# Second norm's tiles turned by a transposing DMA into H, in place of TensorE turns and ScalarE copies

## The chip, the cores and the metric

One Trainium2 chip, all 8 of its cores running the same program, each on its own share of the batch. The time of a run is that of the slowest core, in device microseconds (us); several runs are summed up by their median. Five engines of each core work side by side and wait for each other through semaphores: TensorE (PE; its weight loads are PEld), VectorE (DVE), ScalarE (ACT), GpSimd (POOL) and SyncE (SP), which here only issues DMAs.

## The reference: what is computed

One layer of a decoder on 2048 prompt tokens and 16 x 8 sample tokens for each core (2176 tokens, 17 tiles of 128), model width 1024. Cut to what matters:

```python
h = rmsnorm(x, norm1_g)
z = h @ w_in                      # zx, zg, zp of 512 each
xc = causal_dwconv(zx)            # 4 taps
hl = rg_lru(xc, ...)              # gates, decay, scan over time
mixed = concat(hl * gelu(zg), pool_mixer(zp))
x = x + mixed @ w_out
h2 = rmsnorm(x, norm2_g)          # the second norm
u = h2 @ ffn_up                   # 6144 wide
gate, val = split(causal_dwconv(u))   # 3 taps
x = x + (gelu(gate) * val) @ ffn_down
y = rmsnorm(x, final_g)
```

## The kernel before

**Phase A**, the mixer, goes over the tokens in five segments, k = 0 to 4, of 512, 448, 448, 448 and 320 tokens. For each, TensorE multiplies the first norm's turned tiles in H by w_in (`w_in_mm`, L787: four products zx, four zp, four zg), VectorE does the four-tap convolution straight from PSUM (`taps`, L1216, 12 instructions), GpSimd makes the pooling sums (`half_sums`, L618) and the final product (`mix`, L590), ScalarE the gates (tanh, exp, sqrt, each with a table load), and VectorE the scan (L1268). The w_out product of segment k-1 (`w_out_mm`, L836, one call per tile) runs in segment k.

**The second norm** goes tile by tile, tiles `o` = `O_OF[k-1]` of segment k-1, in segment k: `x1_add` (DVE, L1194) adds the residual into `xb[j % 3]`; `n2_sq` (ACT) squares it into `xn2[j % 2]` for the row sums; `rstd2` (POOL, L553 and L555) makes the factor; `n2_xn` (DVE, L1199) writes the normed bf16 tile into `xn2[j % 2]`. Then `n2_turn` (PE, L773) turns it in eight 128 x 128 blocks into one PSUM bank, and `n2_out` (ACT) copies the bank into `H[:, :, tile_col(j)]`, 128 x 1024. The last two tiles of a segment (`left_of`) are turned in the next segment, the last three of all among the first products of phase B.

**Phase B**, the FFN: `up_mm(pr, si)` multiplies H by a pair of column blocks of ffn_up (L850 for si = 0, L856 for si = 1, 2), with VectorE taps (`up_taps`, `up_first`, L1347), ScalarE evacuation (`up_id`) and gelu, GpSimd gate product (L642). `up_mm` with si = 0 needs tiles 0 to 3 of the second norm, si = 1 tiles to 10, si = 2 all 17. The order is `UP_ORDER`: (0,1), (1,1), (0,0), (1,0), (0,2), (1,2), and then by pairs. Then follow 17 tiles of the down product (L934) and the last norm. TensorE's queue around the boundary, with tiles by their numbers 0 to 16, is: w_out 11, 12, 13, turn 11, up(0,1), turn 12, up(1,1), turn 13, w_out 14, w_out 15, up(0,0), turn 14, w_out 16, turn 15, up(1,0), turn 16, up(0,2), ... ScalarE's and VectorE's follow it: up_id of (0,1), n2_out 12 in its middle, first half of (1,1), n2_out 13, gelu of (0,1), second half of (1,1), square 14, gelu of (1,1), square 15, up_id of (0,0), n2_out 14, square 16; and taps of (0,1) and (1,1), x1_add 14 and 15, n2_xn 14, up_first(0), x1_add 16, n2_xn 15 and 16, up_first(1).

**Every engine's order is fixed by hand.** Each `for` of the blocks is that engine's program order; a wait stops all behind it.

**The ring of PSUM banks.** The eight banks are handed out in a ring in TensorE's own order; `use_bank` takes one, `use_two` an aligned pair (and skips one bank if need be). The user of number n waits for what frees number n - 8 (`wait_bank`). So each turn of the second norm takes a number, and shifts who waits for whom. Freed by: zx by the third tap on it (`v_tap`), zp by ScalarE's copy, gates by tanh, w_out by `x1_add`, up by the last tap (`v_ut`).

**SP's queue** is also in a fixed order. In segment k it issues, for each tile j of `O_OF[k-1]`:

```python
spill_x1(j)                 # waits v_x1 >= j+1
if j + 3 < NTILES:
    load_xb(j + 3)          # waits for the spill, and v_n2xn >= j+1
```

All lines of ScalarE's `act` helper carry L955 in the profile; the second norm's copy is there `ACT ... sb_H<-ps`, as is the first norm's (17 of each).

Of the kernel before, what the change touches and what calls it, by code (L numbers as in the profile page):

```python
# [28 lines left out]
NTILES = NTOK // 128  # L29
# [53 lines left out]
class Eng:  # L83
# [14 lines left out]
    "in_vecs", "in_ident", "in_g1", "in_g2", "in_gf", "in_stlc", "in_sth", "in_stpool", "in_stffn", "in_wa", "in_wx", "in_pw",  # L98
    "in_win0", "in_win1", "in_win2", "in_win3", "in_wout", "in_xa0", "in_xa1", "in_xa2", "in_xa3", "in_xb0", "in_xb1", "in_xb2",
    "in_up0", "in_up1", "in_wda", "in_wdb", "in_wdc0", "in_wdc1", "in_wdc2", "in_wdc3", "in_wdc4", "in_r0", "in_r1", "in_r2",  # L100
    "out_x0", "out_x1", "out_x2", "out_y0", "out_y1", "out_state", "out_ffn",

    "pe_n1", "pe_win", "pe_gate", "pe_pool", "pe_wout", "pe_n2", "pe_up", "pe_down",

    "a_lam", "a_n1sq", "a_h1T", "a_cid", "a_olc", "a_zp", "a_gz", "a_pout", "a_tanh", "a_exp", "a_sqrt", "a_n2sq", "a_h2T",
    "a_uid", "a_ge", "a_ysq",

    "v_zero", "v_der", "v_pw", "v_n1xn", "v_zxs", "v_tap", "v_stap", "v_fixs", "v_fix", "v_xcb", "v_f1", "v_f", "v_fs", "v_scan",
# [6 lines left out]
def build_program():  # L115
# [78 lines left out]
    def number_n1(j):  # L194
        use_bank(("n1", j), "a_h1T", j + 1)

    def number_n2(j):
        use_bank(("n2", j), "a_h2T", j + 1)

    def number_wout(j):  # L200
        use_two(("wout", j), "v_x1", j + 1)

# [37 lines left out]
    for k in range(NSEG):  # L240
        n1 = N1_OF[k + 1] if k + 1 < NSEG else ()
        o = O_OF[k - 1] if k > 0 else ()
        left = left_of(k)
        number_zx(k)
        for j in left[:1]:
            number_n2(j)
        number_zp(k, P_ORD[:2])
        for j in left[1:]:
            number_n2(j)
        if k > 0:  # L250
            for j in n1[:1]:
# [24 lines left out]
        for j in o[1:3]:  # L276
            number_wout(j)
        for j in o[:1]:
            number_n2(j)
        if len(o) == 4:  # L280
            number_wout(o[3])
            number_n2(o[1])
    left, o = left_of(NSEG), O_OF[NSEG - 1]
    number_up(0, 1)
    number_n2(left[0])
    number_up(1, 1)
    number_n2(left[1])
    number_wout(o[0])
    number_wout(o[1])
    number_up(0, 0)  # L290
    number_n2(o[0])
    number_wout(o[2])
    number_n2(o[1])
    number_up(1, 0)
    number_n2(o[2])
    for pr, si in UP_ORDER[4:]:
        number_up(pr, si)
    for j in range(NTILES):
# [3 lines left out]
    with es:  # L302
# [146 lines left out]
        with nc.Block() as block:  # L449
            @block.sync  # L450
            def _(e):
                q = Eng(e)

                def load_xa(j):
                    if j >= 4:
                        q.wait_ge(s["v_n1xn"], j - 3)
                    e.dma_start(out=xa[:, j % 4, :], in_=x_rows(j)).then_inc(s["in_xa%d" % (j % 4)], 16)
# [7 lines left out]
                def spill_x1(j):  # L465
                    q.wait_ge(s["v_x1"], j + 1)
                    e.dma_start(out=x1_d[128 * j:128 * j + 128, :], in_=xb[j % 3]).then_inc(s["out_x%d" % (j % 3)], 16)

                load_xa(0)
                e.dma_start(out=vecs[:, :], in_=vecs_d[:, :]).then_inc(s["in_vecs"], 16)  # L470
                load_xa(1)
# [15 lines left out]
                for k in range(NSEG + 1):  # L487
                    if k + 2 < NSEG:
                        for j in N1_OF[k + 2]:
                            load_xa(j)  # L490
                    if k == NSEG - 1:

                        q.wait_ge(s["v_n1xn"], NTILES)
                        q.wait_ge(s["pe_n1"], NTILES)
                        e.dma_start(out=hc.rearrange("p a b c -> p (a b c)"), in_=stffn_d[:, :]).then_inc(s["in_stffn"], 16)
                    if k > 0:
                        for j in O_OF[k - 1]:
                            spill_x1(j)
                            if j + 3 < NTILES:
                                load_xb(j + 3)  # L500
                q.wait_ge(s["p_olc"], 4)
# [33 lines left out]
            def _(e):  # L535
# [109 lines left out]
                for k in range(NSEG):  # L645
# [31 lines left out]
                        rstd2(j)  # L677
                    if k == 2:

                        q.wait_ge(s["a_h2T"], S_TILE)  # L680
                        q.wait_ge(s["pe_win"], 16)
                        e.tensor_copy(out=H[:, :, C_REST - 2:C_REST], in_=H[:, :, P0 - 2:P0]).then_inc(s["p_gap"], 1)
                    if k + 2 < NSEG:
# [45 lines left out]
            def _(e):  # L729
# [12 lines left out]
                def bank(key):  # L742
                    n = bank_no[key]
                    if n == filled[0] + 1 and freed_by[filled[0]] is None:
                        filled[0] += 1
                    assert n == filled[0], (key, n, filled[0])
                    filled[0] += 1
                    wait_bank(n)
                    return bank_of(key)
# [16 lines left out]
                        ins = e.transpose(out=bk[:, kc * 128:(kc + 1) * 128], in_=xn1[j % 2][:, kc * 128:(kc + 1) * 128], identity=ident[:, :])  # L766
                    ins.then_inc(s["pe_n1"], 1)

                def n2_turn(j):
                    bk = bank(("n2", j)).bitcast(BF16)  # L770
                    q.wait_ge(s["v_n2xn"], j + 1)
                    for kc in range(8):
                        ins = e.transpose(out=bk[:, kc * 128:(kc + 1) * 128], in_=xn2[j % 2][:, kc * 128:(kc + 1) * 128], identity=ident[:, :])  # L773
                    ins.then_inc(s["pe_n2"], 1)

                def w_in_mm(k, i):

                    h = seg_hist(k) if i < 4 else 0
# [61 lines left out]
                def up_mm(pr, si):  # L840
                    u, st = up_no(pr, si), pr // 2
                    q.wait_ge(s["in_up%d" % (st % 2)], 32 * (st // 2 + 1))
                    q.wait_ge(s["a_h2T"], (S_TILE + 1, 11, NTILES)[si])
                    q.wait_ge(s["p_gap"], 2)
                    for gv in range(2):
                        wt = upb[st % 2][:, gv, :, (pr % 2) * 128:(pr % 2) * 128 + 128]
# [15 lines left out]
                for k in range(NSEG):  # L862
# [2 lines left out]
                    left = left_of(k)  # L865
                    for i in range(4):
                        w_in_mm(k, i)
                    for j in left[:1]:
                        n2_turn(j)
                    for c in P_ORD[:2]:  # L870
                        w_in_mm(k, 4 + c)
                    for j in left[1:]:
                        n2_turn(j)
                    if k > 0:
                        for j in n1[:1]:
                            n1_turn(j)
# [27 lines left out]
                            n1_turn(j)  # L904
                    for j in o[1:3]:
                        w_out_mm(k - 1, j)
                    for j in o[:1]:
                        n2_turn(j)
                    if len(o) == 4:
                        w_out_mm(k - 1, o[3])  # L910
                        n2_turn(o[1])

                left, o = left_of(NSEG), O_OF[NSEG - 1]
                up_mm(0, 1)
                n2_turn(left[0])
                up_mm(1, 1)
                n2_turn(left[1])
                w_out_mm(NSEG - 1, o[0])
                w_out_mm(NSEG - 1, o[1])
                up_mm(0, 0)  # L920
                n2_turn(o[0])
                w_out_mm(NSEG - 1, o[2])
                n2_turn(o[1])
                up_mm(1, 0)
                n2_turn(o[2])
                for pr, si in UP_ORDER[4:]:
                    up_mm(pr, si)

# [22 lines left out]
            def _(e):  # L951
# [21 lines left out]
                def n2_sq(j):  # L973
                    q.wait_ge(s["v_x1"], j + 1)
                    if j >= 2:
                        q.wait_ge(s["pe_n2"], j - 1)
                    act(xn2[j % 2], xb[j % 3], AF.Square, scale=1.0 / 32.0, accum_out=stat(1, j, 0)).then_inc(s["a_n2sq"], 1)

                def n2_out(j):
                    q.wait_ge(s["pe_n2"], j + 1)  # L980
                    bk = bank_of(("n2", j)).bitcast(BF16).rearrange("p (k n) -> p k n", k=8)
                    act(H[:, :, tile_col(j):tile_col(j) + 128], bk, AF.Copy).then_inc(s["a_h2T"], 1)

                def conv_id(k, c):
                    L, h = seg_len(k), seg_hist(k)
# [86 lines left out]
                for k in range(NSEG):  # L1072
# [2 lines left out]
                    left = left_of(k)  # L1075
                    for c in range(4):
                        conv_id(k, c)
                    for j in left[:1]:
                        n2_out(j)
                    for c in P_ORD[:2]:  # L1080
                        zp_out(k, c)
                    for j in left[1:]:
                        n2_out(j)
                    if k > 0:
                        for j in n1[:1]:
                            n1_out(j)
# [37 lines left out]
                    root(k)  # L1124
                    for j in o[1:2]:
                        n2_sq(j)
                    for j in o[:1]:
                        n2_out(j)
                    for j in o[2:3]:
                        n2_sq(j)  # L1130
                    if len(o) == 4:
                        n2_out(o[1])
                        n2_sq(o[3])
                    if k + 2 < NSEG:
                        for j in N1_OF[k + 2][:2]:
# [2 lines left out]
                left, o = left_of(NSEG), O_OF[NSEG - 1]  # L1138
                q.wait_ge(s["p_hc"], 4)
                up_id(0, 1, 0)  # L1140
                n2_out(left[0])
                up_id(0, 1, 1)
                up_id(1, 1, 0)
                n2_out(left[1])
                up_gelu(0, 1)
                up_id(1, 1, 1)
                n2_sq(o[0])
# [1 line left out]
                n2_sq(o[1])  # L1149
                up_id(0, 0, 0)  # L1150
                up_id(0, 0, 1)
                n2_out(o[0])
                n2_sq(o[2])
                n2_out(o[1])
                up_gelu(0, 0)
                up_id(1, 0, 0)
                up_id(1, 0, 1)
                n2_out(o[2])
# [326 lines left out]
```

## Time and profile before

| what | value |
|---|---|
| time, median of 3 runs (lowest to highest) | 846.7 us (846.25 to 847.12) |
| the profiled execution | 845.54 us |
| its span on the slowest core, 7 | 843.9 us |
| spans of the 8 cores | 841.1 to 843.9 us |
| PE busy | 742.4 us, 88% of the span |
| DVE, ACT, POOL busy | 501.3, 394.7, 305.1 us |
| DMA moved | 74.34 MB, mean 88 GB/s |

The span runs from the first to the last instruction; the profiled execution's own time is 1.6 us more. Busy times are sums of instructions, and say little of what sets the end: for that one reads the chain of waits, which follows the last instruction back to what released it, and the timeline of each engine, where the bracket behind a row tells how long the engine stood idle before it and who ended that. The times in rows are us from the span's start.

### The profile page before, as it was taken

How to read it: one execution, taken by the hardware profiler on the slowest of the kernel's cores; microseconds unless marked ns; L12 is line 12 of the kernel's file. 1: busy time of each engine (PE TensorE's matmuls, PEld its weight loads, DVE VectorE, ACT ScalarE, POOL GpSimd, SP SyncE). 2: the span in 40 equal slices, each digit the busy share in tenths (PEclk: the TensorE clock that was granted, in tenths of full speed). 3: DMA queues.
4: the chain of work that ended last, by engine and by line, in shares of the span. 5: the costliest groups of instructions: out<-in, count | busy, mean ns of one | idle time of the engine just before them, and what ended most of it. 6: DMA issues, size and time to landing. Idle time of an engine off the chain costs nothing.

```text
span 843.9 us, 11937 instructions; the slowest of 8 cores (841.1 to 843.9 us)
## 1 busy us (share of the span) xinstructions
PE 742.4 (88%) x3898; PEld 376.9 (45%) x3898; DVE 501.3 (59%) x760; ACT 394.7 (47%) x643; POOL 305.1 (36%) x316
## 2 busy tenths in 40 slices
PE   1786488595977888999999999999999999999996
PEld 1243244243444444555555555555555444444442
DVE  3464828649283766888788888878888314222222
ACT  4269186584855645555565555555555211111111
POOL 6054523627247522445344344434443401000000
PEclk9899699798997999999999999999999999999998
DMA  9993115213059422651463344134303955333331
GB/s 188 167 253 115 50 51 150 76 32 119 26 150 155 134 75 57 76 64 21 67 75 31 46 50 52 12 39 51 40 11 51 180 115 169 108 106 105 104 101 50
DMA packets 49757, 74.34 MB, mean 88 GB/s; under 512 B 4256, under 2 KB 34336, under 8 KB 49696
## 3 DMA queue, kind: packets, MB, share of 16 engines
q0 software_dynamic: 35728, 24.42, 23.3%
q1 hardware_dynamic: 13968, 49.17, 19.1%
q8 instruction: 32, 0.52, 0.3%
q14 instruction: 29, 0.24, 0.1%
HBM read 78.66 MB, written 19.32 MB: 116 GB/s over the span
## 4 chain that ended last, share of the span: by engine, by line
PE 74%; DVE 6%; issue 6%; ACT 6%; DMA 4%; POOL 3%; DVEq 0%; POOLq 0%; ACTq 0%; SPq 0%
PE ps L856 31%; PE ps L934 21%; PE ps L850 9%; PE ps L787 7%; ACT sb_arena L955 3%; DMA sb_arena<-w_in 3%; DVE sb_arena L1268 2%; ACT L955 2%; PE ps L836 2%; POOL sb_stats L555 1%; PE ps L816 1%; PE ps L766 1%; DVE sb_arena L1199 1%; DVE sb_arena L1216 1%; PE ps L798 1%
## 5 line engine op out<-in xcount | busy, mean ns | idle before, releaser
L1347 DVE SCALAR_TENSOR_TENSOR sb_arena<-ps,sb_vecs,sb_arena 128x832 f32<-128x832 f32 (+4 forms) x384 | 284.9, 773 | 72.9 <-ACT sb_arena L955 62.9
L856 PE MATMUL ps<-sb_H,sb_xa 128*128 128x418 bf16 (+1 forms) x1536 | 276.6, 341 | 3.9 <-DVE sb_arena L1347 2.2
L955 ACT ACTIVATE sb_arena<-ps,sb_vecs 128x832 f32<-128x832 f32 (+6 forms) x184 | 161.6, 892 | 166.3 <-PE ps L856 137.9
L856 PEld LDWEIGHTS ps<-sb_H,sb_xa 128*128 128x128 bf16 x1536 | 150.5, 98 | 126.8 <-issue 5.8
L642 POOL TENSOR_TENSOR sb_arena<-sb_arena 128x832 bf16<-128x832 f32 (+1 forms) x72 | 124.2, 1724 | 208.0 <-ACT sb_arena L955 177.9
L955 ACT ACTIVATE sb_arena<-sb_arena 128x832 f32<-128x832 f32 (+5 forms) x126 | 102.9, 831 | 184.5 <-DVE sb_arena L1402 157.2
L787 PE MATMUL ps<-sb_H,sb_arena 128*128 128x448 bf16 (+4 forms) x480 | 106.8, 386 | 17.6 <-DVE sb_arena L1216 6.1
L553 POOL TENSOR_SCALAR sb_stats<-sb_stats 128x1 f32<-128x1 f32 x51 | 16.6, 326 | 232.8 <-ACT sb_arena L955 231.8
L850 PE MATMUL ps<-sb_H,sb_xa 128*128 128x512 bf16 x384 | 86.8, 379 | 0.0
L787 PEld LDWEIGHTS ps<-sb_H,sb_arena 128*128 128x128 bf16 x480 | 50.3, 107 | 69.5 <-issue 36.8
L934 PE MATMUL ps<-sb_arena 128*128 128x512 bf16 x340 | 78.9, 379 | 0.0
L934 PE MATMUL ps<-sb_H,sb_arena 128*128 128x512 bf16 x340 | 77.8, 379 | 0.0
L1402 DVE TENSOR_TENSOR sb_arena<-ps,sb_arena 128x1024 f32<-128x1024 f32 x17 | 20.8, 1223 | 92.6 <-PE ps L934 92.6
L766 PE MATMUL ps<-sb_ident,sb_arena 128*128 128x128 bf16 x136 | 14.1, 268 | 57.2 <-DVE sb_arena L1188 36.1
L955 ACT ACTIVATE sb_arena<-ps 128x2 f32<-128x2 f32 (+9 forms) x152 | 39.6, 278 | 38.5 <-PE ps L787 38.5
L850 PEld LDWEIGHTS ps<-sb_H,sb_xa 128*128 128x128 bf16 x384 | 37.5, 98 | 43.4 <-issue 0.3
L955 ACT ACTIVATE sb_H<-ps 128x1024 bf16<-128x1024 bf16 x34 | 34.9, 1029 | 46.3 <-PE ps L766 33.6
L934 PEld LDWEIGHTS ps<-sb_H,sb_arena 128*128 128x128 bf16 x340 | 33.3, 98 | 40.1
L934 PEld LDWEIGHTS ps<-sb_arena 128*128 128x128 bf16 x340 | 33.3, 98 | 40.0
L1405 DVE SCALAR_TENSOR_TENSOR sb_arena<-sb_arena,sb_stats,sb_xa 128x1024 f32<-128x1024 f32 x17 | 21.8, 1284 | 42.7 <-POOL sb_stats L555 42.7
L1194 DVE TENSOR_TENSOR sb_arena<-ps,sb_arena 128x1024 f32<-128x1024 f32 x17 | 20.7, 1222 | 37.8 <-PE ps L836 37.7
L1188 DVE SCALAR_TENSOR_TENSOR sb_arena<-sb_xa,sb_stats,sb_arena 128x1024 bf16<-128x1024 f32 x17 | 24.4, 1440 | 28.1 <-POOL sb_stats L555 24.7
(86 smaller groups left out, 613.9 us busy)
## 6 DMA issues: line engine op xcount, KB each, us to landing
sb_xa<-ffn_up POOLq DMA_DIRECT2D x24, 512.0 KB, 11.4
x1s<-sb_arena SPq DMA_DIRECT2D x17, 512.0 KB, 5.6
sb_arena<-x1s SPq DMA_DIRECT2D x17, 512.0 KB, 5.4
y<-sb_arena SPq DMA_DIRECT2D x17, 512.0 KB, 3.8
sb_xa<-xp SPq DMA_DIRECT2D x16, 512.0 KB, 9.1
sb_arena<-xp SPq DMA_DIRECT2D x16, 512.0 KB, 5.0
sb_arena<-ffn_down POOLq DMA_DIRECT2D x5, 512.0 KB, 15.4
sb_arena<-w_in POOLq DMA_DIRECT2D x2, 1024.0 KB, 29.7
```

The source lines that it names most:

```text
L642: e.tensor_tensor(out=actT[:, pr, c0:c0 + L], in0=acc_u[u % NACC][:, 0, 0:L], in1=acc_u[u % NACC][:, 1, 0:L], op=ALU.mult).then_inc(s["p_g ...
L766: ins = e.transpose(out=bk[:, kc * 128:(kc + 1) * 128], in_=xn1[j % 2][:, kc * 128:(kc + 1) * 128], identity=ident[:, :])
L787: ins = e.matmul(bk[:, 0:L + h], lhsT=w_in_bf[:, kc, m * 128:(m + 1) * 128], rhs=H[:, kc, col - h:col + L], start=(kc == 0), stop=(kc == 7))
L850: ins = e.matmul(bk, lhsT=wt[:, kc, :], rhs=H[:, kc, 0:512], start=(kc == 0), stop=(kc == 7))
L856: ins = e.matmul(bk[:, SLOT_AT + n0 * i:SLOT_AT + n0 * i + UP_N[i]], lhsT=wt[:, kc, :], rhs=H[:, kc, c0 + n0 * i:c0 + n0 * i + UP_N[i]], s ...
L934: ins = e.matmul(bk[:, half * 512:half * 512 + 512], lhsT=actT[:, c, j * 128:(j + 1) * 128], rhs=wd_of(c, half), start=(c == 0), stop=(c = ...
L955: return e.activation(out=out, in_=in_, func=func, **kw)
L1188: e.scalar_tensor_tensor(out=xn1[j % 2], in0=xa[:, j % 4, :], scalar=stat(0, j, 2), in1=g1r, op0=ALU.mult, op1=ALU.mult).then_inc(s["v_n1x ...
L1194: e.tensor_tensor(out=xb[j % 3], in0=two_of(("wout", j))[:, :], in1=xb[j % 3], op=ALU.add).then_inc(s["v_x1"], 1)
L1347: e.scalar_tensor_tensor(out=o_, in0=i_, scalar=vcol(V_FCW, a * 48 + ch), in1=o_, op0=ALU.mult, op1=ALU.add).then_inc(s["v_ut"], 1)
L1402: e.tensor_tensor(out=xr[j % 3], in0=two_of(("down", j))[:, :], in1=xr[j % 3], op=ALU.add).then_inc(s["v_yadd"], 1)
L1405: e.scalar_tensor_tensor(out=yb[j % 2], in0=xr[j % 3], scalar=stat(2, j, 2), in1=gfr, op0=ALU.mult, op1=ALU.mult).then_inc(s["v_yst"], 1)
```

## The change

A tile of the second norm is no longer turned by TensorE nor copied by ScalarE. SP issues one transposing DMA per tile, which reads `xn2[j % 2]` (128 x 1024 bf16, 256 KB) and writes `H[:, :, tile_col(j) : +128]`. It stands in SP's queue behind the spill of the tile and ahead of the load of tile j + 3, and waits for `n2_xn(j)`. What waited for `a_h2T` or `pe_n2` waits for two new semaphores, `h2T0` and `h2T1` (even and odd tiles, 16 per DMA): the square that overwrites `xn2` two tiles on, the up products, and GpSimd's small copy at k = 2. The turns' numbers in the ring of banks fall away.

```diff
@@ ring of banks
-    def number_n2(j):
-        use_bank(("n2", j), "a_h2T", j + 1)
...
         number_zx(k)
-        for j in left[:1]:
-            number_n2(j)
         number_zp(k, P_ORD[:2])
-        for j in left[1:]:
-            number_n2(j)
...
@@ SyncE
+                def turn_n2(j):
+
+                    q.wait_ge(s["v_n2xn"], j + 1)
+                    e.dma_start_transpose(out=H[:, :, tile_col(j):tile_col(j) + 128], in_=xn2[j % 2]).then_inc(s["h2T%d" % (j % 2)], 16)
+
...
                             spill_x1(j)
+                            turn_n2(j)
                             if j + 3 < NTILES:
                                 load_xb(j + 3)
@@ GpSimd
-                        q.wait_ge(s["a_h2T"], S_TILE)
+                        q.wait_ge(s["h2T%d" % ((S_TILE - 1) % 2)], 16 * ((S_TILE + 1) // 2))
@@ TensorE
-                def n2_turn(j):
-                    bk = bank(("n2", j)).bitcast(BF16)
-                    q.wait_ge(s["v_n2xn"], j + 1)
-                    for kc in range(8):
-                        ins = e.transpose(out=bk[:, kc * 128:(kc + 1) * 128], in_=xn2[j % 2][:, kc * 128:(kc + 1) * 128], identity=ident[:, :])
-                    ins.then_inc(s["pe_n2"], 1)
...
-                    q.wait_ge(s["a_h2T"], (S_TILE + 1, 11, NTILES)[si])
+                    done = (S_TILE + 1, 11, NTILES)[si]
+                    q.wait_ge(s["h2T0"], 16 * ((done + 1) // 2))
+                    q.wait_ge(s["h2T1"], 16 * (done // 2))
...
                 up_mm(0, 1)
-                n2_turn(left[0])
                 up_mm(1, 1)
-                n2_turn(left[1])
                 w_out_mm(NSEG - 1, o[0])
                 w_out_mm(NSEG - 1, o[1])
                 up_mm(0, 0)
-                n2_turn(o[0])
                 w_out_mm(NSEG - 1, o[2])
-                n2_turn(o[1])
                 up_mm(1, 0)
-                n2_turn(o[2])
@@ ScalarE
                     if j >= 2:
-                        q.wait_ge(s["pe_n2"], j - 1)
+                        q.wait_ge(s["h2T%d" % (j % 2)], 16 * (j // 2))
                     act(xn2[j % 2], xb[j % 3], AF.Square, scale=1.0 / 32.0, accum_out=stat(1, j, 0)).then_inc(s["a_n2sq"], 1)
-
-                def n2_out(j):
-                    q.wait_ge(s["pe_n2"], j + 1)
-                    bk = bank_of(("n2", j)).bitcast(BF16).rearrange("p (k n) -> p k n", k=8)
-                    act(H[:, :, tile_col(j):tile_col(j) + 128], bk, AF.Copy).then_inc(s["a_h2T"], 1)
...
                 up_id(0, 1, 0)
-                n2_out(left[0])
                 up_id(0, 1, 1)
                 up_id(1, 1, 0)
-                n2_out(left[1])
                 up_gelu(0, 1)
                 up_id(1, 1, 1)
                 n2_sq(o[0])
```

## Rows read from the trace of the kernel before

**Rows 1.** The page: PE's busy tenths in 40 slices of 21.1 us.

```profile
PE   1786488595977888999999999999999999999996
```

**Rows 2.** PE's timeline, phase B's beginning: start, us, instruction, idle before.

```profile
323.94 11.44 PE L856 MATMUL ps<-sb_H,sb_xa 128*128 128x418 bf16 x64 [1.68 <-ACT sb_H L955]
```

**Rows 3.** The turns' line: instructions, ns min/median/max, first and last start.

```profile
L773 PE MATMUL ps<-sb_ident,sb_arena x136: 216/219/314, 129.5 to 322.0; 128*128 128x128 bf16 x136
```

**Rows 4.** DVE's timeline: the twelve taps of segments 1, 2, 3.

```profile
95.19 7.18 DVE L1216 SCALAR_TENSOR_TENSOR sb_arena<-ps,sb_vecs,sb_arena 128x448 f32<-128x448 f32 x12
...
149.27 7.18 DVE L1216 SCALAR_TENSOR_TENSOR sb_arena<-ps,sb_vecs,sb_arena 128x448 f32<-128x448 f32 x12
...
201.70 7.18 DVE L1216 SCALAR_TENSOR_TENSOR sb_arena<-ps,sb_vecs,sb_arena 128x448 f32<-128x448 f32 x12
```

**Rows 5.** ACT's timeline: table loads ahead of the gates of segments 1, 2, 3.

```profile
108.80 1.28 ACT L955 ACT_TABLE_LOAD   x1
...
166.27 1.28 ACT L955 ACT_TABLE_LOAD   x1
...
216.01 1.28 ACT L955 ACT_TABLE_LOAD   x1
```

**Rows 6.** PE's timeline: segment 2 after its bank wait, and segment 3's zp.

```profile
154.93 1.01 PE L766 MATMUL ps<-sb_ident,sb_arena 128*128 128x128 bf16 x8 [9.12 <-DVE sb_arena L1216]
155.74 4.77 PE L787 MATMUL ps<-sb_H,sb_arena 128*128 128x448 bf16 x16
...
194.46 3.19 PE L787 MATMUL ps<-sb_H,sb_arena 128*128 128x448 bf16 x16
```

**Rows 7.** POOL's timeline: the pooling sums of segment 3.

```profile
205.45 7.60 POOL L618 TENSOR_TENSOR sb_arena<-sb_arena 128x462 f32<-128x462 bf16 x6 [0.33 <-POOL sb_arena L659]
```

**Rows 8.** DVE's timeline: norms of tiles 1 and 4.

```profile
133.73 1.27 DVE L1199 SCALAR_TENSOR_TENSOR sb_arena<-sb_arena,sb_stats 128x1024 bf16<-128x1024 f32 x1
...
185.39 1.27 DVE L1199 SCALAR_TENSOR_TENSOR sb_arena<-sb_arena,sb_stats 128x1024 bf16<-128x1024 f32 x1
```

**Rows 9.** ACT's timeline: squares of tiles 3 and 6.

```profile
141.29 1.06 ACT L955 ACTIVATE sb_arena<-sb_arena 128x1024 bf16<-128x1024 f32 x1 [4.42 <-DVE sb_arena L1194]
...
191.82 1.06 ACT L955 ACTIVATE sb_arena<-sb_arena 128x1024 bf16<-128x1024 f32 x1 [2.65 <-DVE sb_arena L1194]
```

**Rows 10.** Timeline of all engines, from phase A's end into phase B.

```profile
283.02 5.80 PE L856 MATMUL ps<-sb_H,sb_xa 128*128 128x418 bf16 x32
...
291.86 6.62 DVE L1347 SCALAR_TENSOR_TENSOR sb_arena<-ps,sb_vecs,sb_arena 128x832 f32<-128x832 f32 x6
...
294.27 4.58 PE L856 MATMUL ps<-sb_H,sb_xa 128*128 128x418 bf16 x16 [2.18 <-DVE sb_arena L1347]
...
299.47 1.02 ACT L955 ACTIVATE sb_H<-ps 128x1024 bf16<-128x1024 bf16 x1 [6.24 <-PE ps L773]
...
303.74 2.27 DVE L1347 SCALAR_TENSOR_TENSOR sb_arena<-ps,sb_vecs,sb_arena 128x832 f32<-128x832 f32 x2 [5.26 <-ACT sb_arena L955]
...
311.06 2.37 DVE L1347 SCALAR_TENSOR_TENSOR sb_arena<-ps,sb_vecs,sb_arena 128x383 f32<-128x383 f32 x6 [0.19 <-ACT sb_arena L955]
...
315.19 1.23 DVE L1194 TENSOR_TENSOR sb_arena<-ps,sb_arena 128x1024 f32<-128x1024 f32 x1 [0.70 <-PE ps L836]
...
318.19 3.62 PE L850 MATMUL ps<-sb_H,sb_xa 128*128 128x512 bf16 x16
...
318.85 1.28 DVE L1199 SCALAR_TENSOR_TENSOR sb_arena<-sb_arena,sb_stats 128x1024 bf16<-128x1024 f32 x1 [1.25 <-POOL sb_stats L555]
```

**Rows 11.** DMA issues: out<-in, queue, count, KB each, median us to landing.

```profile
x1s<-sb_arena SPq DMA_DIRECT2D x17, 512.0 KB, 5.6
...
y<-sb_arena SPq DMA_DIRECT2D x17, 512.0 KB, 3.8
...
o_h<-sb_arena SPq DMA_DIRECT2D x1, 34.0 KB, 4.5
```

**Rows 12.** DMA queues of the whole span: packets, MB, share of 16 engines.

```profile
q0 software_dynamic: 35728, 24.42, 23.3%
```

More of the change, by code:

```diff
@@ L100 @@
     "in_up0", "in_up1", "in_wda", "in_wdb", "in_wdc0", "in_wdc1", "in_wdc2", "in_wdc3", "in_wdc4", "in_r0", "in_r1", "in_r2",
-    "out_x0", "out_x1", "out_x2", "out_y0", "out_y1", "out_state", "out_ffn",
-    "pe_n1", "pe_win", "pe_gate", "pe_pool", "pe_wout", "pe_n2", "pe_up", "pe_down",
-    "a_lam", "a_n1sq", "a_h1T", "a_cid", "a_olc", "a_zp", "a_gz", "a_pout", "a_tanh", "a_exp", "a_sqrt", "a_n2sq", "a_h2T",
[1 row of a table added]
+    "pe_n1", "pe_win", "pe_gate", "pe_pool", "pe_wout", "pe_up", "pe_down",
+    "a_lam", "a_n1sq", "a_h1T", "a_cid", "a_olc", "a_zp", "a_gz", "a_pout", "a_tanh", "a_exp", "a_sqrt", "a_n2sq",
     "a_uid", "a_ge", "a_ysq",
@@ L277, in build_program @@
             number_wout(j)
-        for j in o[:1]:
-            number_n2(j)
         if len(o) == 4:
             number_wout(o[3])
-            number_n2(o[1])
     left, o = left_of(NSEG), O_OF[NSEG - 1]
     number_up(0, 1)
-    number_n2(left[0])
     number_up(1, 1)
-    number_n2(left[1])
     number_wout(o[0])
@@ L290, in build_program @@
     number_up(0, 0)
-    number_n2(o[0])
     number_wout(o[2])
-    number_n2(o[1])
     number_up(1, 0)
-    number_n2(o[2])
     for pr, si in UP_ORDER[4:]:
@@ L867, in _ @@
                         w_in_mm(k, i)
-                    for j in left[:1]:
-                        n2_turn(j)
                     for c in P_ORD[:2]:
                         w_in_mm(k, 4 + c)
-                    for j in left[1:]:
-                        n2_turn(j)
                     if k > 0:
@@ L906, in _ @@
                         w_out_mm(k - 1, j)
-                    for j in o[:1]:
-                        n2_turn(j)
                     if len(o) == 4:
                         w_out_mm(k - 1, o[3])
-                        n2_turn(o[1])
                 left, o = left_of(NSEG), O_OF[NSEG - 1]
                 up_mm(0, 1)
-                n2_turn(left[0])
                 up_mm(1, 1)
-                n2_turn(left[1])
                 w_out_mm(NSEG - 1, o[0])
@@ L1077, in _ @@
                         conv_id(k, c)
-                    for j in left[:1]:
-                        n2_out(j)
                     for c in P_ORD[:2]:
                         zp_out(k, c)
-                    for j in left[1:]:
-                        n2_out(j)
                     if k > 0:
@@ L1126, in _ @@
                         n2_sq(j)
-                    for j in o[:1]:
-                        n2_out(j)
                     for j in o[2:3]:
@@ L1131, in _ @@
                     if len(o) == 4:
-                        n2_out(o[1])
                         n2_sq(o[3])
@@ L1151, in _ @@
                 up_id(0, 0, 1)
-                n2_out(o[0])
                 n2_sq(o[2])
-                n2_out(o[1])
                 up_gelu(0, 0)
@@ L1157, in _ @@
                 up_id(1, 0, 1)
-                n2_out(o[2])
                 before = (1, 0)
```

1 line of the change is left out of this document (removed), and 1 row of the table SEM_NAMES.

## The prediction

> **What bounds the kernel now.** I read the page first. Its slices of PE [rows 1] show two halves: up to about the fifteenth slice (some 320 us) TensorE has gaps, behind it there are none until the end. PE's timeline at the border shows where phase B begins: the first product that needs all 17 tiles starts at 323.94, after a wait for ScalarE's last copy into H [rows 2]. From there on TensorE is the bound and the change touches nothing of it, so the question is by how much the 323.94 moves. Next I read the turns themselves: 136 instructions, the first at 129.5, the last at 322.0 [rows 3]. Eight of them hold PE some 0.44 us between their neighbours' starts, 7.5 us over 17 tiles, and a copy holds ACT 1.02 us [rows 10], 17.4 us in all. Neither sum is the gain: in phase A PE and ACT mostly wait, so I went through the engines' timelines segment by segment and asked which wait ends last.
>
> The order of a segment is: DVE's twelve taps start [rows 4]; the ninth frees PSUM banks for PE; ACT's copies and the pool products follow, then a table load and the gates [rows 5], w_out, DVE's adds and scans, and the squares and factors that end with the next segment's taps. DVE, ACT and POOL hand this chain on; PE's turns are on it only where they hold up something else.
>
> **The removed ring numbers.** Counting the ring of banks in both orders: in segment 2 before, PE's first-norm turn takes number 79 and waits for the ninth tap (number 71). Behind it stand two zp products. That is the wait of 9.12 us, after which 8 turns and 16 matmuls take 1.01 and 4.77 [rows 6]. Without the two second-norm turns ahead of it, that turn and the first of the two zp products need banks that x1_add has freed, so they run early, and only 8 matmuls and one turn stand behind the taps. Segment 1 has no left-over turns and is already so ordered. It is the measure: from the taps' start to the table load it takes 108.80 - 95.19 = 13.6 us, segment 2 166.27 - 149.27 = 17.0 and segment 3 216.01 - 201.70 = 14.3 [rows 4, 5]. Segment 2 has one more square of 1.04 (of a length with [rows 9]) in between, so it gains 17.0 - 13.6 - 1.0 = 2.4 us. Segment 3 has one square less than segment 1, but the pooling sums of POOL end at 205.45 + 7.60 = 213.05 [rows 7], and two pool products, ACT's last two copies and the wait between them come behind that, some 2 us: a table load at 215.0, a gain of 1.0. In segment 4 the same sums are later still than PE, and I book nothing. Segment 0 and 1 have nothing to gain. The turns of 0.44 us at the ends of segments are covered by DVE, which is busy from its scans to the last norm; booked at nothing (7.5 us if that cover were gone).
>
> **The border.** Before, PE runs up(0,1) from 283.02 for 5.8 us; the second half of up(1,1) waits for a bank and starts at 294.27; ACT's copy of tile 13 (299.47) holds the evacuation of that half, and DVE stands idle 5.26 until 303.74 [rows 10]. In the new ring both ups find banks that the adds have freed, and no copy stands in ACT's queue. So: up(0,1) 282.6 to 288.4, up(1,1) to 294.2, w_out 14 and 15 of 3.5 each to 301.2, up(0,0) to 304.7, w_out 16 to 308.1, up(1,0) to 311.6 (each 16 matmuls of 512, as the 3.62 row). DVE's eight taps run without the gap: 291.86 + 6.62 + 2.27 - 0.1 = 300.6. x1_add 14 starts there; from an add to its norm takes 318.85 - 315.19 = 3.7, the norm 1.3: tile 14 is normed at 305.5. up_first(0) takes 315.19 - 0.70 - 311.06 = 3.4 [rows 10] and begins when ACT, behind two squares and a gelu, has evacuated it, about 306.4: to 309.9. x1_add 16 then, its norm 3.7 later at 313.6, ended at 314.9. Before, that norm ended at 318.85 + 1.28 = 320.1: the tile is ready 5.2 us sooner. There the copy's place is taken by a DMA.
>
> **The transposing DMA.** No row shows one. It moves 256 KB from SBUF to SBUF on SP's queue. The rows nearest are SP's own: 3.8 us to landing for 512 KB out to y, 5.6 for the spills of 512 KB, 4.5 even for 34 KB [rows 11]. So size hardly counts there; if turning costs nothing more, it lands in 3.8 to 5.6. I take D = 4.5. The upper bound, if it is cut finely: 1024 rows of 128 elements as packets of the kind that q0 moves, 23.3% x 16 x 843.9 us / 35,728 = 88 ns each [rows 12], over 16 engines 5.6 us, and the 4.5 of a small one on top: 10.1. The lower bound is 3.8. I take the plain value since a hardware queue that moves half a megabyte in 3.8 us has room for this. The Trainium skill speaks for it, in "DMA: Bandwidth & Descriptors", section "Latency and other measured facts": 261 GB/s for transposing DMAs, an estimated 1.0 us for a tile, and with the 2.0 us of fixed cost that the page's section on the anatomy of a DMA gives, 3.0; by it the sum would be 1.5 us lower. No row here can confirm it.
>
> At the border up(0,2) can start at 314.9 + 4.5 + 0.1 = 319.5, 4.4 sooner than 323.94. PE has then been idle since 311.6, some 8 us. After 9.12 us of idleness its 16 matmuls took 4.77, while warm ones of the same shape took 3.19 [rows 6]: the lower granted clock costs 1.6. Net 2.8 us.
>
> Who waits for the DMA otherwise: the square of tile j overwrites the buffer that the turn of j - 2 reads. Tile 4's norm ends at 186.66, square 6 starts at 191.82: 5.2 us of room. Tile 1's ends at 135.00, square 3 starts at 141.29: 6.3 [rows 8, 9]; segment 3 repeats segment 1. Both squares are on the chain (their row sums feed POOL, whose factors feed the taps), so what D has over the room is paid at once. At 4.5: nothing. On SP's queue the turn adds an issue ahead of load j + 3 and the next spill; the load already waited for the same norm, and its tile is added at least 10 us later. GpSimd's copy at k = 2 needs tile 2, turned 50 us before. The up products need their tiles long after they land, except up(0,2).
>
> **Sum.** 2.4 + 1.0 + 2.8 = 6.2 us off the profiled execution's 845.54: 839.3. The median stands 1.2 above that execution: 840.5. With D from 3.8 to 5.6 it is 839.8 to 842.0; without the two ring gains 843.9. The likeliest case's own range is 838.5 to 844.
>
> **Rivals.**
> - *A slow turn* (slower; 0.22). D is near its upper bound. In segments 1, 2 and 3 the squares wait 3.8, 4.9 and 3.8; at the border square 16 waits for the turn of 14 (305.5 + 10.1 against 311.1: 4.5) and the last turn is 5.6 longer: 22.6 against the 6.2 gained, so 863. At D = 8 it is 1.7 + 2.8 + 1.7 + 2.4 + 3.5 = 12.1, and 852.6. It decides from D = 6.8 on, where the waits are 0.5, 1.6, 0.5, 1.2 and 2.3. For it: 2-byte elements scattered over 128 partitions resemble no row; against: the rows of the same queue. The Trainium skill states a rule for it: "VectorE: DVE Perf Modes", section "The three transpose paths", gives 1309 ns for a 128 x 128 bf16 turn by DMA and 390 ns by TensorE; eight in a row would be an estimated 10.5 us. The trace has 0.22 us for each of TensorE's [rows 3], and nothing for the DMA.
> - *A middling turn* (D of 5.6 to 7; 0.11): the squares' waits eat the gain, 842 to 847.
> - *The ring gains don't come* (0.07), since POOL's sums or ACT's queue set the table load in segment 2 too: 843.9, still faster.
> - *Turns in series that never catch up*, including SP's queue held for each (0.03). From the first norm's end at 128.7, 17 turns of T end at 128.7 + 17 T, past 323.9 from T = 11.5 on; at T = 20, twice the upper bound, phase B starts 145 us late: 990.
> - The forecast keeps 0.57.
>
> What this measurement can tell from no change is 0.2%, 1.7 us. Faster by more: 0.57 + 0.07 + 0.05 of the middling = 0.69. Within: 0.06. Slower: 0.25. The range takes in the middling case and the slow one up to D = 8: 838 to 854.
>
> **What would show it.** The landing time of the transposing DMA in the table of issues is the first thing to read. Then: the table loads of segments 2 and 3 at 14.6 and 13.3 us from their taps; DVE's eight taps at the border without a gap; up(0,2) at about 316 (3.4 us of ring gain and 4.4 of the border sooner than 323.94), after an idle PE of 8 us and with a low granted clock in its first matmuls. Wrong if ACT's squares wait for a DMA in segments 1 to 3, if PE waits longer than 9 us at the border, or if loads of xb come late.

## The result, and the profile after

| | us, median (lowest to highest) | ratio to before, 95% interval |
|---|---|---|
| before | 846.48 (844.57 to 847.12) | 1 |
| after | 840.63 (839.53 to 840.96) | 0.9928 (0.9912 to 0.9944) |
| after, measured again beside the experiments | 839.53 (837.88 to 841.12) | 0.9929 (0.991 to 0.9947) |

The change makes the kernel 0.7% faster, some 6 us. The forecast was 840.5. In some executions one half of the chip's cores ran at a lower granted clock and took some per cent longer; the medians and ratios here and below are of the others. The profiled execution took 839.53 us; its slowest core is core 0 (838.0 us), where before it was core 7. The cores start the segments at times that differ by a few us, so rows of both cores are used below, and stretches are compared rather than points in time.

First the DMA that no row before could price. These lines are of the kernel after, core 0: the transposing DMA's own line (ns that it holds SP's queue, min/median/max), and the us from its issue to its landing.

```profile
L457 SPq DMA_TRANSPOSE sb_H<-sb_arena x17: 1232/1244/2219, 128.5 to 312.7; - x17
...
DMA to landing us min/median/max: 3.1/4.6/6.6
```

It lands in 4.6 us in the median (4.5 was taken), and it holds SP's queue 1.24 us, where most plain DMAs of that queue hold it 0.33 to 0.54.

Next the segments, on DVE's and ACT's timelines of core 0, as [rows 4, 5]: the twelve taps of segments 2, 3 and 4, and the table loads ahead of the gates of segments 2 and 3.

```profile
148.98 7.18 DVE L1173 SCALAR_TENSOR_TENSOR sb_arena<-ps,sb_vecs,sb_arena 128x448 f32<-128x448 f32 x12
...
198.96 7.18 DVE L1173 SCALAR_TENSOR_TENSOR sb_arena<-ps,sb_vecs,sb_arena 128x448 f32<-128x448 f32 x12
...
247.17 5.58 DVE L1173 SCALAR_TENSOR_TENSOR sb_arena<-ps,sb_vecs,sb_arena 128x320 f32<-128x320 f32 x12
```

```profile
163.84 1.28 ACT L929 ACT_TABLE_LOAD   x1
...
212.51 1.28 ACT L929 ACT_TABLE_LOAD   x1
```

From taps to table load: 163.84 - 148.98 = 14.86 us in segment 2 (17.0 before), 13.55 in segment 3 (14.31 before). On PE's timeline one sees why; the rows answer to [rows 6].

```profile
146.60 1.01 PE L757 MATMUL ps<-sb_ident,sb_arena 128*128 128x128 bf16 x8 [4.66 <-DVE sb_arena L1145]
...
154.53 3.15 PE L771 MATMUL ps<-sb_H,sb_arena 128*128 128x448 bf16 x8 [3.94 <-DVE sb_arena L1173]
```

The first norm's turn no longer waits for the taps: it runs 8 us ahead of the matmuls that do, and 8 matmuls and one turn, in place of two turns and 16 matmuls, come behind the wait. From the taps of segment 2 to those of segment 4 core 0 took 101.2 us before (147.01 to 248.19) and takes 98.2 now (148.98 to 247.17).

The cores are not alike here. Over the same stretch core 7 gained 3.2 us (101.4 to 98.2), cores 0 and 1 3.0 and 3.2, core 2 2.8, and cores 3 to 6 4.4 to 4.9. The difference lies in segment 2's zg product, 32 matmuls behind the table load: core 7 before (7.90 us on every core), core 3 and core 0 after.

```profile
168.89 7.90 PE L787 MATMUL ps<-sb_H,sb_arena 128*128 128x448 bf16 x32
```

```profile
165.19 6.22 PE L771 MATMUL ps<-sb_H,sb_arena 128*128 128x448 bf16 x32
```

```profile
166.83 7.22 PE L771 MATMUL ps<-sb_H,sb_arena 128*128 128x448 bf16 x32
```

In the 6 to 8 us of these matmuls the granted clock was 0.79 of the full 2.4 GHz before (169 to 177), 1.00 on core 3 after (165 to 171.3), and 0.82 on core 0 (166 to 174). PE's wait for the taps had fallen from 9.1 to 3.9 us; whether that is what raised the clock, no run tells.

Then the border, as [rows 2, 10], on PE's and DVE's timelines of core 0.

```profile
279.00 11.44 PE L842 MATMUL ps<-sb_H,sb_xa 128*128 128x418 bf16 x64
...
316.14 12.86 PE L842 MATMUL ps<-sb_H,sb_xa 128*128 128x418 bf16 x64 [6.72 <-DMA sb_H<-sb_arena]
```

```profile
289.47 8.80 DVE L1304 SCALAR_TENSOR_TENSOR sb_arena<-ps,sb_vecs,sb_arena 128x832 f32<-128x832 f32 x8
298.19 2.34 DVE L1151 TENSOR_TENSOR sb_arena<-ps,sb_arena 128x1024 f32<-128x1024 f32 x2
...
310.43 2.21 DVE L1156 SCALAR_TENSOR_TENSOR sb_arena<-sb_arena,sb_stats 128x1024 bf16<-128x1024 f32 x1 [1.31 <-POOL sb_stats L546]
```

up(0,1) and up(1,1) run as one block of 64 matmuls; DVE's eight taps have no gap; tile 16 is normed at 312.64, and 3.5 us later phase B begins, 7.8 us sooner than core 7's 323.94 before. Core 0's own row of before is this:

```profile
321.49 11.44 PE L856 MATMUL ps<-sb_H,sb_xa 128*128 128x418 bf16 x64 [1.68 <-ACT sb_H L955]
```

So core 0 itself begins phase B 5.4 us sooner; it had come to the taps of segment 2 2.0 us later than before. PE was idle for 6.72 us, and its first 64 matmuls take 12.86, against 11.44 in the block of 279.00: the lower granted clock costs 1.4 here, 2.1 on core 7, where the block takes 13.50, and up to 2.7 on core 4 (14.15):

```profile
314.18 13.50 PE L842 MATMUL ps<-sb_H,sb_xa 128*128 128x418 bf16 x64 [6.69 <-DMA sb_H<-sb_arena]
```

The granted clock stands in the table by stretches (core 0; behind the busy times PEclk, DMA share and GB/s): 0.89 of the full 2.4 GHz over the 14 us from 316, so part of the time at 1.2, where the first 14 us of phase B before had 1.00 on core 7.

```profile
316.00:330.00 14.00, 13.86 (x70) 7.30 (x71) 6.50 (x6) 5.53 (x9) 2.85 (x2) 0.89 0.20 38
```

On core 7, whose taps of segment 1 start within 1.0 us of those before, phase B begins 9.8 us sooner and the span is 836.2 in place of 843.9: 0.9 from the earlier start, 3.2 in the segments, 5.7 from the taps of segment 4 (250.62 before, 246.57 after) to up(0,2), less 2.1 for the clock.

One wait was not expected. Core 0 of the kernel after, GpSimd's waits (us in total, times, longest), and DVE's norm of tile 11:

```profile
POOL sb_arena L623 <- DMA sb_arena<-stffn: 8.2, 1, 8.2
```

```profile
278.14 1.28 DVE L1156 SCALAR_TENSOR_TENSOR sb_arena<-sb_arena,sb_stats 128x1024 bf16<-128x1024 f32 x1 [1.09 <-POOL sb_stats L546]
```

GpSimd waits for the load of the FFN's state, and its factor for the norm comes 1.09 us late by it. In both kernels GpSimd issues its own loads of ffn_up 3.2 us after the taps of segment 4. SP issued the state's load 2.5 us (core 0) and 3.2 us (core 7) after these taps before the change; behind the turns it issues it 6.2 us after them on core 0 and 4.3 on core 7, behind GpSimd's. So it lands in 14.3 us on core 0 (5.6 before) and in 11.7 on core 7 (7.5 before).

### The profile page after: what moved, and what is told of

Same layout as the page of the kernel before. It is cut to its first block, busy times and chain, and to the rows that moved or that the text cites. A ratio compares the mean times of both kernels' runs of the same rounds, so it can differ in the third digit from the quotient of the medians.

```text
span 838.0 us, 11638 instructions; the slowest of 8 cores (832.6 to 838.0 us)
## 1 busy us (share of the span) xinstructions
PE 735.5 (88%) x3762; PEld 369.8 (44%) x3762; DVE 500.9 (60%) x760; ACT 378.1 (45%) x626; POOL 303.6 (36%) x316
## 4 chain that ended last, share of the span: by engine, by line
PE 70%; DMA 8%; issue 7%; DVE 6%; ACT 5%; POOL 4%; DVEq 0%; POOLq 0%; ACTq 0%; SPq 0%
PE ps L842 31%; PE ps L908 18%; PE ps L836 9%; PE ps L771 6%; DMA sb_arena<-w_in 4%; ACT sb_arena L929 3%; DMA sb_H<-ffn_down 3%; PE ps L820 2%; DVE sb_arena L1225 2%; ACT L929 1%; POOL sb_stats L546 1%; PE ps L800 1%; DVE sb_arena L1173 1%; PE ps L782 1%; POOL sb_arena L609 1%
## 5 line engine op out<-in xcount | busy, mean ns | idle before, releaser
L771 PE MATMUL ps<-sb_H,sb_arena 128*128 128x448 bf16 (+4 forms) x480 | 104.4, 380 | 25.4 <-DVE sb_arena L1173 10.8
L546 POOL TENSOR_TENSOR sb_stats<-sb_stats,sb_mhalf 128x1 f32<-128x1 f32 x51 | 35.4, 694 | 7.6
```

The costliest lines, as they stand in the source:

```text
L546: e.tensor_tensor(out=stat(kind, j, 2), in0=stat(kind, j, 1), in1=mhalf[:, :], op=ALU.pow).then_inc(s[name], 1)
L771: ins = e.matmul(bk[:, 0:L + h], lhsT=w_in_bf[:, kc, m * 128:(m + 1) * 128], rhs=H[:, kc, col - h:col + L], start=(kc == 0), stop=(kc == 7))
```

## The experiments

All ratios are to the kernel before, measured on the same chip; differences between two kernels are taken from their ratios.

**The old ring with the new DMAs.** Two kernels keep the numbers of the turns as blanks, the second in the segments alone.

```diff
+    def skip_bank():
+        freed_by.append(None)
...
         number_zx(k)
+        for j in left[:1]:
+            skip_bank()
         number_zp(k, P_ORD[:2])
+        for j in left[1:]:
+            skip_bank()
...
     number_up(0, 1)
+    skip_bank()
     number_up(1, 1)
+    skip_bank()
...
-                    if n == filled[0] + 1 and freed_by[filled[0]] is None:
+                    while filled[0] < n and freed_by[filled[0]] is None:
                         filled[0] += 1
```

(and likewise behind w_out of the first tile and of the fourth, and at the border's other three turns; the number eight behind a blank waits for the bank's last real user). What was expected of the first, of the second, and of the changed kernel run beside them:

> The changed kernel, but each removed turn still uses up its number in the ring of PSUM banks, with no work behind it. Theory 1 (the ring numbers are the gain in the segments and half of the gain at the border): segments 2 and 3 reach their gates' table load 2.1 and 0.8 us later again, and at the border the second half of up(1,1) waits for a bank again; together some 5 us slower than the changed kernel, within 1 us of before. Theory 2 (the removed work of TensorE and ScalarE is the gain, 7.5 and 17.4 us of busy time): no slower than the changed kernel, 5.9 us faster than before.

> As the old ring, but only in the segments; the border keeps the new numbers. Theory 1: 2.9 us slower than the changed kernel, about 3 us faster than before, with the border as in the changed kernel. Theory 2: as the changed kernel, 5.9 us faster than before.

> The changed kernel again, beside the others of this call. All theories: the ratio of the first measurement, 0.993 of before, some 5.9 us faster; transposing DMAs land in about 4.6 us in the median.

The first took 846.49 us, ratio 1.0012 (0.9997 to 1.0026); the second 842.35, ratio 0.996 (0.9946 to 0.9974); the changed kernel again 0.9929. So with the ring's numbers as they were, taking eight matmuls and a copy per tile off TensorE and ScalarE, and putting a DMA in their place, gives nothing in all. The numbers in the segments are worth about 2.6 us (0.996 against 0.9929; 2.9 expected), those at the border about 4.4 (1.0012 against 0.996), together 7.0 where some 5 were expected. PE's timeline of the first kernel, core 3, shows the old waits back, without any turn of the second norm in the queue:

```profile
155.39 1.01 PE L772 MATMUL ps<-sb_ident,sb_arena 128*128 128x128 bf16 x8 [8.78 <-DVE sb_arena L1188]
...
294.62 4.66 PE L857 MATMUL ps<-sb_H,sb_xa 128*128 128x418 bf16 x16 [3.16 <-DVE sb_arena L1319]
...
322.67 13.25 PE L857 MATMUL ps<-sb_H,sb_xa 128*128 128x418 bf16 x64 [6.12 <-DMA sb_H<-sb_arena]
```

The nothing is a sum of two things. From the taps of segment 4 to up(0,2) core 3 takes 71.7 us here (250.95 to 322.67), where before it took 73.3: without the copies in ScalarE's queue DVE idles 1.7 us ahead of its last two taps of 832 columns, not 5.26. But PE now stands idle 6.1 us for the DMA, and its next 64 matmuls take 13.25 in place of 11.44. In the segments the stretches from taps to taps are those of before (52.3 and 48.9 on core 3, 51.0 to 52.4 and 48.9 to 50.6 over the cores), so there the removed work itself gives nothing. What this pair does not tell is whether other numbers, with the turns left on TensorE, would have given the same gain.

**The turn behind the load.** In SP's queue `turn_n2(j)` is put below `load_xb(j + 3)`.

```diff
                             spill_x1(j)
-                            turn_n2(j)
                             if j + 3 < NTILES:
                                 load_xb(j + 3)
+                            turn_n2(j)
```

> The changed kernel with each transposing DMA issued behind the load of tile j + 3 in place of ahead of it. The load waits for its spill, and the turn then shares the DMA engines with it. Theory 1 (a turn may take 5.2 us after the norm in segment 2 and 6.3 in segments 1 and 3, and beyond that the square two tiles on waits, at one us for one): in segments 1 and 3 the turns of tiles 1 and 8 land some 10 us after the norm, in segment 2 that of tile 4 some 8: waits of 3.6, 2.8 and 3.6, together about 10 us slower than the changed kernel, 4 us slower than before. Theory 2 (turns are hidden in the segments in any case, only the last one counts): no change to the changed kernel, 5.9 us faster than before.

839.82 us, ratio 0.9933 (0.9914 to 0.9953): no difference to the changed kernel. The squares did wait, as ACT's waits on core 0 show:

```profile
ACT sb_arena L929 <- DMA sb_H<-sb_arena: 33.8, 6, 6.7
```

But ACT would have waited for x1_add most of that time anyway. The turn of tile 1 was issued at 137.27 and landed 4.7 later, 7.9 after its norm, not 10: square 3 started at 141.94, 1.0 after its x1_add had ended, and square 6 at 189.56, again 1.0 late. From the taps of segment 1 to those of segment 2 core 0 took 53.3 us, 1.6 more than in the changed kernel; such delays are within the interval. The expectation had overrated how much the DMAs hinder each other. This neither confirms nor refutes that a late turn costs one us for one.

**The turn in pieces.** Each tile by four DMAs of two blocks, and by eight of one block; the thresholds of `h2T0` and `h2T1` grow by as much.

```diff
-                    e.dma_start_transpose(out=H[:, :, tile_col(j):tile_col(j) + 128], in_=xn2[j % 2]).then_inc(s["h2T%d" % (j % 2)], 16)
+                    for c in range(0, 8, 2):
+                        e.dma_start_transpose(out=H[:, c:c + 2, tile_col(j):tile_col(j) + 128], in_=xn2[j % 2][:, c * 128:(c + 2) * 128]).then_inc(s["h2T%d" % (j % 2)], 16)
```

> The changed kernel with each tile turned by four DMAs of two blocks in place of one of eight. A single one holds SP's queue 1.24 us and lands 3.1 us after its issue at the least. Theory 1 (the squares have 5.2 to 6.3 us of room after the norm and the border has none; beyond it one us costs one us): the tile is turned some 4 x 1.2 + 1.9 = 6.7 us after its norm, 3.6 later than now: next to nothing in the segments (0.4 to 1.5 each), 3.6 at the border: 4 to 7 us slower than the changed kernel, about even with before. Theory 2 (a turn's time is set by its blocks, not by its count of DMAs): no change to the changed kernel.

> The changed kernel with each tile turned by eight DMAs of one block. Theory 1: turned 8 x 1.2 + 1.9 = 11.5 us after its norm, so squares wait 5.2, 6.3 and 5.2 in segments 1 to 3, and at the border the square of tile 16 some 6 and the last turn 8.4 more: 31 us slower than the changed kernel, some 25 slower than before: the slow turn of the prediction, made by hand. If waits in the segments overlap with others, 15 to 25 slower than the changed kernel. Theory 2: no change.

Four pieces: 854.1 us, ratio 1.0087 (1.0064 to 1.0111), 13.4 us over the changed kernel. Eight: 910.54, ratio 1.0775 (1.0742 to 1.0808), 72 us over it. Both are slower than expected (4 to 7, and 31), and SP's own line (eight pieces, core 2) and SP's timeline at the border (four pieces, core 0) tell why:

```profile
L458 SPq DMA_TRANSPOSE sb_H<-sb_arena x136: 1093/1234/2233, 125.6 to 388.3; - x136
...
DMA to landing us min/median/max: 2.2/2.4/11.4
```

```profile
311.35 5.03 SPq L458 DMA_TRANSPOSE sb_H<-sb_arena  x4
316.49 0.52 SPq L452 DMA_DIRECT2D x1s<-sb_arena  x1
318.26 5.03 SPq L458 DMA_TRANSPOSE sb_H<-sb_arena  x4
323.39 0.53 SPq L452 DMA_DIRECT2D x1s<-sb_arena  x1
324.02 5.11 SPq L458 DMA_TRANSPOSE sb_H<-sb_arena  x4
```

A transposing DMA holds SP's queue about 1.24 us whether it turns one block or eight. So a tile in four pieces holds it 5.0 to 6.5 us, in eight 10 to 11, and then the tiles stand in line behind each other. In the kernel of four, the stretches between the taps grow by 2.1, 1.6 and 1.2 us against the changed kernel (56.2, 51.6 and 49.4 on core 0, against core 7's 54.2, 50.0 and 48.2; the first of them is 51.6 to 54.2 over the changed kernel's cores), and from the taps of segment 4 to up(0,2) it takes 76.7 against 67.6: 9 us, where the expectation had 3.6 for the last tile alone. Of these 9, 5.0 are the last link: from the norm of tile 16 (322.13) to up(0,2) (330.64) it takes 8.5 in place of 3.5, since its first piece is issued at 324.02, behind the pieces of tile 15. In the kernel of eight PE stands idle 32 us at the border:

```profile
391.02 9.25 PE L843 MATMUL ps<-sb_H,sb_xa 128*128 128x418 bf16 x40 [32.20 <-DMA sb_H<-sb_arena]
```

It shows two of the prediction's rivals at once, made by hand: the slow turn, and turns in series, with an SP queue held some 11 us per tile.

**The last tile by TensorE.** Tiles 0 to 15 by DMA, tile 16 by a turn behind up(1,0) and a copy (with a number in the ring for it, and up(0,2) waiting for the copy).

```diff
@@ TensorE
                 up_mm(1, 0)
+                n2_turn(16)
@@ ScalarE
                 up_id(1, 0, 1)
+                n2_out(16)
@@ SyncE
-                            turn_n2(j)
+                            if j < NTILES - 1:
+                                turn_n2(j)
```

> The changed kernel, but the last tile, 16, is turned by TensorE and copied by ScalarE as before; 16 tiles by DMA. At the border both engines stand idle then, and a turn and copy take about 0.6 + 1.0 and two hand-overs, 2.0 us, where the DMA takes 3.1 + 0.35. Theory 1 (the DMA's landing is the last link of the border's chain): up(0,2) starts 1.4 us sooner, 1.4 us faster than the changed kernel, 7.3 faster than before. Rival (PE's idle time and its lower clock decide, and the turn keeps PE no warmer): the same start, less gained.

836.63 us, ratio 0.9896 (0.9875 to 0.9917); against 0.9929 that is 2.8 us, and the 1.4 expected lies within what the two intervals leave open. PE's timeline, core 0:

```profile
311.34 0.61 PE L766 MATMUL ps<-sb_ident,sb_arena 128*128 128x128 bf16 x8 [3.30 <-DVE sb_arena L1174]
```

ScalarE's copy follows at 312.05 for 1.02 us, and up(0,2) starts at 313.53, 66.3 us after the taps of segment 4 (67.5 to 69.0 over the cores of the changed kernel). From the norm of tile 16 to up(0,2) it takes 2.3 us, where the DMA took 3.5. The rival was right on one point: the turn does not keep PE warm, and the 64 matmuls behind it take 13.04 on core 0, 12.74 to 14.20 over the cores.

**The state's load one segment earlier.**

```diff
-                    if k == NSEG - 1:
+                    if k == NSEG - 2:
 
                         q.wait_ge(s["v_n1xn"], NTILES)
```

> The changed kernel with the 768 KB load of the FFN state issued one segment earlier in SP's queue. In the changed kernel's trace GpSimd waits 8.2 us for it on core 0 and 3.6 on core 7, since it now falls behind GpSimd's own ffn_up loads. Theory 1 (that wait is passed on to the decay squares, the scans and the border on the slowest core): up(0,2) starts 1.4 us sooner on core 0 counted from the taps of segment 4, nothing on core 7; 0.5 to 1.4 us faster than the changed kernel. Rival (the wait is hidden on all cores): no difference.

837.51 us, ratio 0.9917 (0.9889 to 0.9945). The wait of GpSimd is gone from the trace, and on its slowest core up(0,2) comes 67.6 us after the taps of segment 4 (67.5 to 68.4 over the cores). The time is not told apart from the changed kernel's: expected were 0.5 to 1.4 us, and the interval is wider. What the wait costs in the median time stays open; in the changed kernel's trace it is the 1.09 us of DVE on core 0.

**A product that needs fewer tiles, ahead of up(0,2).**

```diff
-UP_ORDER = ((0, 1), (1, 1), (0, 0), (1, 0), (0, 2), (1, 2)) + tuple((pr, si) for pr in range(2, NPAIR) for si in range(3))
+UP_ORDER = ((0, 1), (1, 1), (0, 0), (1, 0), (2, 1), (0, 2), (1, 2), (2, 0), (2, 2)) + tuple((pr, si) for pr in range(3, NPAIR) for si in range(3))
...
-                    if u % 6 == 5:
+                    if u == 6 or (u % 6 == 5 and u > 5):
 
-                        st = u // 6
+                        st = 0 if u == 6 else u // 6
```

The second part makes GpSimd issue the next loads of ffn_up one product later, behind the product that is last to read the buffer.

> The changed kernel with one up product that needs only 11 tiles, up(2,1), moved ahead of up(0,2). Theory 1 (PE waits 6.7 us at the border for the last turn and pays 1.4 to 2.2 us more in its first matmuls for the lower granted clock, and nothing else is late): the product of 5.6 us fills the idle time, and the clock stays high: 7 us faster than the changed kernel, 13 faster than before. Rival (VectorE, GpSimd or the ffn_up loads are late next): less than 3 us faster than the changed kernel.

> Both the product moved up and the state's load one segment earlier. Theory 1: the two add up, 7.5 to 8.4 us faster than the changed kernel, 833 us or a little less. Rival: the state's load is hidden, and it is as the fill alone.

> The kernel before with up(2,1) moved ahead of up(0,2), as in the filled kernel. Theory 1 (before the change TensorE's queue at the border is held by the turns themselves, which wait for the norms of tiles 14 and 15 ahead of w_out 16 and up(1,0), so the product moved up can only cover the 1.7 us wait for the last copy): 1.7 us faster than before. Rival (the product moved up is worth as much here as behind the change): 8 us faster than before.

With the changed kernel: 831.45 us, ratio 0.9833 (0.9809 to 0.9856), 8 us better than the change alone. With the state's load too: 830.99, ratio 0.983 (0.9808 to 0.9853), the same, so the sum of the two was not shown. The same order in the kernel before: 843.33, ratio 0.9975 (0.9959 to 0.999), 2.1 us (expected 1.7). PE's timeline of the filled kernel, core 6:

```profile
308.21 5.80 PE L842 MATMUL ps<-sb_H,sb_xa 128*128 128x418 bf16 x32
...
315.03 11.44 PE L842 MATMUL ps<-sb_H,sb_xa 128*128 128x418 bf16 x64 [1.02 <-DMA sb_H<-sb_arena]
```

The product covers 5.7 of the 6.7 us, and the next block takes 11.44, the full clock's time, on all eight cores. So the product got back nearly all that the idle stretch and the low clock behind it had cost. In the kernel before, PE's queue is blocked by turns ahead of w_out 16 and up(1,0), which no later product can cover: the change made the room that this one uses. The change together with the product moved up is 1.7% under before, the fastest of these versions, with or without the state's load.

## Why the prediction was right, step by step

- *The ring numbers in the segments.* Right in mechanism, somewhat large in size: 2.1 and 0.8 us from taps to table load, against 2.4 and 1.0. In all, from the taps of segment 2 to those of 4, 3.0 us on core 0 and 3.2 on core 7 against 3.4 booked. That fewer turns and copies by themselves gain nothing there was shown by the old ring, whose stretches are those of before. Not foreseen: on cores 3 to 6 the zg product of segment 2 ran at the full clock, 6.22 us in place of 7.90, and they gained 4.4 to 4.9 in all.
- *The border.* Booked at 4.4 us. On core 7 the stretch from the taps of segment 4 to up(0,2) fell from 73.3 to 67.6, 5.7 us, on core 0 from 73.3 (321.49 - 248.19) to 69.0, 4.3, and on the other cores by 4.6 to 5.9. The term was under-sized by the DMA: from the norm of tile 16 to up(0,2) 4.6 us were booked, and it took 3.5, since the last turn landed 3.07 us after its issue. DVE's stretch from x1_add 14 to the norm of tile 16 took 14.45 us, booked as 14.3. That up(0,2) started at 316.14 on core 0, where the forecast said about 316, is chance: the forecast counted from core 7's rows, and there it started at 314.18.
- *The DMA's price.* 4.5 taken, 4.6 the median of 17 on core 0 (3.9 on core 7). The plain rows of the same queue [rows 11] were the right neighbours; the upper bound of 10.1, from packets of the other queue [rows 12], was far off. The prediction's estimate of 3.0 from the Trainium skill's figures in "DMA: Bandwidth & Descriptors" (261 GB/s in "Latency and other measured facts", and a fixed cost of 2.0 us, which the section "Anatomy of one DMA — SWDGE (gpsimd) path" gives for DMAs of GpSimd's path, where this one is on SP's) is close to the fastest landing, 3.1; the median was 3.3 to 4.6 over the cores. The Trainium skill's figure that spoke against the change ("VectorE: DVE Perf Modes", "The three transpose paths", 1309 ns for one 128 x 128 turn) is near what a DMA of one block holds the queue in the pieces, 1.24 us; the estimate of 10.5 us, eight of them in a row, did not come true, since one DMA of eight blocks holds the queue no longer and lands after 3.1 us at the least.
- *SP's queue.* The step "the turn adds an issue" missed its length, 1.24 us and not the 0.33 of a plain issue, and who stands behind it: the state's load. In the pieces the length is what makes them slow.
- *The low clock.* 1.6 booked, 1.4 on core 0, 2.1 on core 7 and up to 2.7 on core 4; with the idle time filled, none. PE's idle time was 6.7 us, not some 8.
- *The squares.* "At 4.5: nothing" held for the time. But the room was worked out for segments 1 to 3 alone: in segment 4 the square of tile 13 waits for the turn of tile 11 on six of the eight cores (on core 3 it starts 0.8 us after its x1_add has ended). DVE shows no gap by it there, so it cost nothing.
- *The slow turn's point of decision*, D = 6.8. The step priced D alone. The kernel of four pieces, whose last tile landed 6 to 7 us after its first issue, is 7 us slower than before and 13 than after, not even: what was left out is that the pieces of one tile wait for those of the tile ahead in SP's queue.
- *What was missed*: the state's load, which SP reaches later behind the turns. No term of the sum speaks of it. That the faster segments are not needed for it is shown by the old ring, where GpSimd waits 7.4 us for it on core 3 with the segments as slow as before. It is one reason why core 0 gained less at the border than core 7 (GpSimd waited 8.2 us there and 3.6 on core 7, and the 1.09 us of DVE are on core 0's path), but the run without the wait was too uncertain to show a price.

That 840.5 met 840.63 is in part luck, these errors cancelling: on core 0 a smaller gain in the segments and a wait not foreseen, on the other cores a larger gain at the border, and a cost of the clock that differs from core to core.

## What to carry to other kernels

Where banks are handed out in a ring, an operation taken out changes who waits for whom, and this can be worth more than its busy time: count the ring by hand in both orders before adding up busy times. A transposing DMA in place of TensorE is hidden when its result is needed several us later, and if a tile is turned by one instruction; look also at what stands behind it in its queue. Where it becomes the last link of a chain, put work that does not need it in front of the wait.

## What the runs showed of the hardware

A transposing DMA on SP's queue holds the queue 1.24 us in the median for 1, 2 or 8 blocks of 128 x 128 bf16 (most plain ones: 0.33 to 0.54). It lands 2.3 to 2.9 us after its issue in the median over the cores for one or two blocks; for eight in 3.1 to 6.6 in the changed kernel, and in up to 11.4 where it is issued right behind a load. After 6.7 to 7.0 us of idleness TensorE ran its next 64 matmuls in 12.86 to 14.15 us in place of 11.44, over the cores of one run; after 1.0 to 1.4 us of idleness, in 11.44. A turn of 0.61 us with 3.3 us of idleness ahead of it and 1.6 behind did not keep the clock up: 12.74 to 14.20.
